# Odd mixer: the two coarsest score levels as three blocks of one square

**Trace summary.** The page is one execution under the profiler, slowest core; times in us unless marked ns, Lnnn a source line. Parts: engine busy times, 40 slices in busy tenths (PEclk is TensorE's granted clock), DMA queues, the critical chain, the costliest instruction groups (busy, mean ns, idle before and its releaser), DMA issues.

```text
span 3095.0 us, 41221 instructions
## 1 busy us (share of the span) xinstructions
PE 2980.2 (96%) x17952; PEld 1706.2 (55%) x17952; DVE 732.2 (24%) x1737; ACT 398.3 (13%) x980; POOL 251.7 (8%) x339
## 2 busy tenths in 40 slices
PE   7998999999999999899989999989999999999998
PEld 3546654444459998676647777454444444444434
DVE  1327732000046666300141000242000000000002
ACT  1114220000022222100031000131000000000001
POOL 2113310000012222200000000000000000000030
PEclk9999999999999999999999999999999999999999
DMA  9860022122132222344334443319999999999993
GB/s 359 320 253 3 15 82 82 41 102 82 41 86 60 76 76 90 109 162 181 119 116 156 162 161 113 126 55 361 359 403 384 385 403 383 384 403 384 384 403 131
DMA packets 214210, 618.59 MB, mean 200 GB/s; under 512 B 6840, under 2 KB 54168, under 8 KB 207504
## 3 DMA queue, kind: packets, MB, share of 16 engines
q1 hardware_dynamic: 206128, 594.30, 50.7%
q0 software_dynamic: 7296, 20.54, 2.0%
q10 hardware_dynamic: 608, 1.12, 0.1%
HBM read 608.67 MB, written 7.26 MB: 199 GB/s over the span
## 4 chain that ended last, share of the span: by engine, by line
PE 89%; DVE 4%; DMA 3%; issue 2%; ACT 1%; PEld 0%; PEldq 0%; POOL 0%; POOLq 0%; ACTq 0%; DVEq 0%; SPq 0%
PE ps_main L675 13%; PE ps_main L712 7%; PE ps_moe_down L3322 6%; PE ps_second L675 6%; PE ps_moe_up L3272 6%; PE ps_moe_gate L3272 6%; PE ps_main L2113 6%; PE ps_lin L1509 4%; PE ps_moe_down L3330 3%; PE ps_moe_gate L3277 3%; PE ps_moe_up L3277 3%; PE ps_second L712 3%; PE ps_main L2136 2%; PE ps_main L562 1%; PE ps_mod L1438 1%
## 5 line engine op out<-in xcount | busy, mean ns | idle before, releaser
L675 PE MATMUL ps_main<-hT,ring_buf 128*128 128x256 f32 (+2 forms) x1408 | 450.4, 481 | 6.5 <-DVE ffn_hiddenT L763 3.2
L675 PEld LDWEIGHTS ps_main<-hT,ring_buf 128*128 128x128 f32 x1408 | 264.0, 190 | 193.2 <-issue 169.4
L712 PE MATMUL ps_main<-ring_buf,ffn_hiddenT 128*128 128x512 f32 x528 | 228.9, 593 | 1.8 <-issue 1.8
L675 PE MATMUL ps_second<-hT,ring_buf 128*128 128x256 f32 (+1 forms) x896 | 194.4, 379 | 5.8 <-DMA ring_buf<-in_w_ffn_up_dram 4.6
L2113 PE MATMUL ps_main<-ring_buf,hT 128*128 128x256 f32 (+1 forms) x992 | 196.1, 352 | 0.3 <-issue 0.3
L675 PEld LDWEIGHTS ps_second<-hT,ring_buf 128*128 128x128 f32 x896 | 168.7, 192 | 32.5 <-issue 5.2
L3495 DVE TENSOR_TENSOR moe_hidden_buf<-moe_silu_buf,ps_moe_up 128x768 f32<-128x768 f32 (+1 forms) x32 | 27.3, 854 | 665.0 <-PE ps_moe_up L3277 665.0
L2113 PEld LDWEIGHTS ps_main<-ring_buf,hT 128*128 128x128 f32 x992 | 166.4, 191 | 17.8 <-issue 0.6
L712 PEld LDWEIGHTS ps_main<-ring_buf,ffn_hiddenT 128*128 128x128 f32 x528 | 99.5, 190 | 127.7 <-issue 127.6
L1509 PE MATMUL ps_lin<-ring_buf,hT 128*128 128x448 f32 (+1 forms) x384 | 133.6, 501 | 1.0 <-ACT hT L1569 1.0
L3272 PE MATMUL ps_moe_up<-ring_buf,moe_xg_buf 128*64 128x512 f32 (+1 forms) x672 | 131.8, 544 | 0.0
(11 more groups left out here) (547 smaller groups left out, 3523.9 us busy)
## 6 DMA issues: line engine op xcount, KB each, us to landing
ring_buf<-in_w_exp_down_dram SPq DMA_DIRECT2D x17, 4096.0 KB, 18.5
ring_buf<-in_w_exp_up_dram SPq DMA_DIRECT2D x16, 4096.0 KB, 18.7
ring_buf<-in_w_exp_gate_dram SPq DMA_DIRECT2D x15, 4096.0 KB, 19.9
mod_pieces<-in_mod_w_dram SPq DMA_DIRECT2D x40, 1024.0 KB, 6.6
moe_third<-in_w_exp_gate_dram SPq DMA_DIRECT2D x9, 4096.0 KB, 19.6
moe_third<-in_w_exp_up_dram SPq DMA_DIRECT2D x8, 4096.0 KB, 19.1
moe_third<-in_w_exp_down_dram SPq DMA_DIRECT2D x7, 4096.0 KB, 18.6
ring_buf<-in_odd_w_in_dram SPq DMA_DIRECT2D x40, 512.0 KB, 6.2
```

Of the source, the lines that this page charges most:

```text
L675: mm = nc.tensor.matmul(ps[:, lo:wide], view[:, k, i * P:(i + 1) * P], hT[:, k, first_col + lo:first_col + wide], start=k == 0, stop=k == ...
L712: mm = nc.tensor.matmul(ps_y[i % 2][:, h, :], hidT[:, b, i * P:(i + 1) * P], view[:, b, h * 512:(h + 1) * 512], start=first, stop=end)
```

**Starting point.**

- time, median of 3 runs: 3098.1 us (3096.65 to 3101.57)
- profiled execution: its own time, its span: 3096.89 us, 3095.0 us
- busy in the span: PE 2980.2 us (96%), DVE 732.2, ACT 398.3, POOL 251.7
- 948 to 1230 us, seven heads (282 us): PE 278.61, DVE 177.81, ACT 64.11, POOL 57.94; granted clock 1.00
- predicated copies of the merge (L2398): 96 of 128 x 256, 42.6 us, mean 444 ns
- score products (L2136, weights from the scaled keys): 384 passes of 128 x 128, mean 275 ns

**Computes.**

```python
def _chunk_gla(q, k, v, g, s0):
    ...
        G = jnp.cumsum(gc, axis=2)
        decay = jnp.exp(jnp.where(tri, G[:, :, :, None, :] - G[:, :, None, :, :], -jnp.inf))
        scores = jnp.einsum('bhik,bhjk,bhijk->bhij', qc, kc, decay)
        o = jnp.einsum('bhij,bhjv->bhiv', scores, vc) + jnp.einsum('bhik,bhkv->bhiv', qc * jnp.exp(G), s)

def _odd_mixer(h_ctx, h_lat, w_in, lower_bounds, layer, out_norm, ctx_out):
    ...
    for d, f in enumerate((f_fwd, f_bwd)):
        log_f = jnp.logaddexp(jnp.log(lb[d]), jnp.log1p(-lb[d]) + jax.nn.log_sigmoid(...))
        k = -jnp.expm1(log_f)
        dirs.append(_directional_scan(q, k, i, log_f, n_ctx, reverse=(d == 1)))
    o_lat = _gated_readout(dirs[0][1] + dirs[1][1], og[:, :, n_ctx:], out_norm)
```

**Change tried.** Three blocks in the place of two squares, and a merge that starts at level 1.

Levels 0 and 1 are written into the place of level 1: the half square of the level-1 keys of half `1 - d` with all queries, the level-1 quarter of half `d`, and the level-0 quarter that joins the halves. The place of level 0 stays empty. The mask of level 1 is made the sum of the two masks once, ahead of the heads. The merge goes over levels 1 to 7: pairs (1, 2), (3, 4), (5, 6), and 7 by itself.

```diff
+            HALF = P // 2
...
-                    for l in range(NL - 1):
+                    lo = mine(U).start
+
+                    def block(l, x, a, b):
+                        nc.tensor.matmul(ps[x * HALF:(x + 1) * HALF, 1, a * HALF:b * HALF],
+                                         kd[:, d, l, lo + x * HALF:lo + (x + 1) * HALF],
+                                         qd[:, d, l + 1, lo + a * HALF:lo + b * HALF], start=True, stop=True)
+                    block(1, 1 - d, 0, 2)
+                    block(1, d, d, d + 1)
+                    block(0, d, 1 - d, 2 - d)
+                    for l in range(2, NL - 1):
                         key = kd[:, d, l, mine(U)] if LEVELS[l] > 1 else kT_of(U)
                         nc.tensor.matmul(ps[:, l, :], key, qd[:, d, l + 1, mine(U)], start=True, stop=True)
...
-                    made_by, mine = scores_of(U), merged[:, U % 2, :, :]
+                    made_by = scores_of(U)
...
                     for r in range(ROUNDS):
-                        levels = slice(r * PLACES, (r + 1) * PLACES)
+                        levels = slice(1 + r * PLACES, min(1 + (r + 1) * PLACES, NL))
                         which = mask_table[:, UNITS[U % 4][0], levels, :]
+                        mine = merged[:, U % 2, 0:levels.stop - levels.start, :]
...
                 link_v(nc.vector.tensor_scalar(gain[:, :], gain[:, :], 0.5, None, ALU.mult))
+                link_v(nc.vector.tensor_tensor(mask_table[:, :, 1, :], mask_table[:, :, 1, :], mask_table[:, :, 0, :],
+                                               ALU.add))
```

**Forecast.** TensorE was taken to set the odd mixer's end, with VectorE's savings off the path. Overlapping blocks save 0.11 us times 32, 3.5 us, taken as about 3 us: 3095 us, 3090 to 3103 in 8 cases of 10.

**Outcome.** The kernel needs nearly the same time, 0.28% more.

The changed kernel took 3105.84 us (median of 20 runs, 3100.77 to 3115.21), the kernel before 3097.76 us (20 runs, 3089.40 to 3102.91). The ratio is 1.0028, with a 95% interval of 1.0021 to 1.0035: slower by 0.28%, where 0.1% faster was forecast.

A forecast was written before the change was run, and what follows sets the result against it.

The forecast's parts named there:

- VectorE is off the path: Odd mixer: the third copy at half width saves VectorE some 0.15 us, 32 times, or 5 us, none on the path.
- the blocks overlap in the two halves of the array: Levels 0 and 1, odd mixer: six passes take about 0.33 us instead of 0.444; 0.11 us saved, times 32, 3.5 us.
- the pace of 64-wide passes from the experts: Experts: 512-column passes with 64-wide weights in alternate halves come every 0.220 us, half of what their columns would cost alone.
- The way to slower that the forecast named: Short passes no faster than 0.111 us, no overlap: two more in 32 units, 7.1 us, 3105 us; slower by over 0.2%: 0.12.

**Why the prediction was wrong.**

**That VectorE is off the path: right.** The forecast said that TensorE sets the end in the odd mixer and that a shorter merge brings nothing. The three copies went from 1.40 to 1.25 us. With VectorE's part of the change alone, and all eight full squares computed by TensorE as before, the kernel took 3096.80 us beside 3094.47 us, a ratio of 1.0007 (0.9992 to 1.0022), and the stage of the odd mixer 356.3 us beside 356.6. The forecast passed over one wait of TensorE for VectorE in the stage, 0.5 us once; it is the same in both kernels.

**That the blocks overlap in the two halves of the array: right, and too small.** The forecast had the six passes at about 0.33 us against 0.444 us of the four that they replace. With the three blocks computed twice in a row the second set of six passes cost 0.24 us. The overlap gives 0.2 us in each of the 32 units (8 heads of 4), some 6.5 us, where 3.5 us was forecast.

**The step that failed: the sum had no term for the change of weight width itself.** It took the pace of 64-wide passes from the experts, a later stage of the program where 64-wide and 32-wide passes follow each other by the dozen, and put three blocks of it between 128-wide passes at the same pace. (That pace is 0.218 us by starts, 6.54 us for 30; the 0.220 us that was read comes from the group's duration, and the difference does not matter.) Going from 128-wide to 64-wide weights and back costs about 0.33 us, in three parts. The first narrow pass starts 0.09 us late; its weights are loaded only when it begins, and not 0.22 us ahead as in the kernel before. The first six narrow passes take 0.38 us where a second set right behind them takes 0.24, so that the next full load starts 0.14 us later than the narrow passes would need. The full passes behind then take another 0.10 us, as the first of them starts together with its load. 0.33 less 0.20 of overlap is 0.13 us; the rows of one unit give 0.12 to 0.13, and the heads, 42.66 against 42.18 us for four units, 0.12 us. That makes 3.8 us in 32 units, and the stage of the changed kernel was 3.8 and 3.9 us longer in two profiles.

The number of changes was tested by itself. With the same blocks set apart, full squares between them, there are three changes there and back in a unit instead of one, and the stage grew by 32.3 us over before, 1.01 us a unit; three times 0.33 is 0.99. And with the same six passes made from full weights the late start was gone: the 16 projection passes in front took 3.46 us again, not 3.55. So the change of width is the main cause of the loss in the stage, and it is shown. It is not the whole of the loss, as the last part of this section says.

The price of going in stood in the trace of the kernel before, in another stage, where eight full passes (L913) are followed by 64-wide ones (L918) at a granted clock of 1.00:

```profile
305.81 1.08 PEld L913 LDWEIGHTS ps_main<-even_A,ring_buf 128*128 128x128 f32 x8
306.02 1.05 PE L913 MATMUL ps_main<-even_A,ring_buf 128*128 128x128 f32 x8
307.01 0.20 PEld L918 LDWEIGHTS ps_main<-even_A,hT 128*64 128x64 f32 x4
307.01 0.44 PE L918 MATMUL ps_main<-even_A,hT 128*64 128x128 f32 x4
```

Eight passes at 0.111 us would be through at 306.91; the narrow ones start at 307.01, 0.10 us late, and their load starts with them, where that of the full passes started 0.21 us ahead.

The Trainium skill has a rule for this on the page "TensorEngine Tiling (Array Packing)", section "Tiling Modes", Key Properties: a change of the tiling mode, as against a change of the tile alone, drains TensorE. The trace of the changed kernel agrees: the first narrow load and the next full one each begin no sooner than their own pass (1087.27 and 1087.65 us). The page gives no price, and here it is about 0.33 us there and back.

**The way to slower that the forecast named was not the one that came.** It was that a short pass with its own load goes no faster than 0.111 us and that nothing overlaps, 7.1 us. With 64-wide weights six passes cost 0.24 us. It holds for 128-wide weights: with the same six passes made from full weights every pass cost 0.111 us, whatever its columns, and the stage was 6.9 us longer than before. The 3105 us of that way was close to the 3105.84 measured by chance: the stage lost 3.9 us and not 7.1, and the rest came from elsewhere.

**The loss outside the stage.** In the medians the change cost 8 us, and the stage gives 3.9 of them. Beside the runs of before whose clock is listed it cost 9.8 and 9.9 us in the means of its two sets. The changed kernel ran there at a mean granted clock of 0.9884 and 0.9888, the kernel before at 0.9902 and 0.9906. A line through all 86 runs of all kernels has 2.3 us for 0.001 of clock, so that 0.0018 makes about 4 us. At equal clock the change costs 5.8 to 6.0 us, so that some 2 us, about three standard errors, are neither in the stage nor in the clock; where they lie stays open.

What is lost to the clock lies outside the stage, which runs at 1.00 in every profile. The two profiles of the changed kernel are 11.6 and 10.5 us longer than that of the kernel before; 6.0 and 3.5 us of it lie ahead of the stage, where the programs are alike, and 1.8 and 3.1 us behind it. In one of them the clock ahead of the stage is 0.97 against 0.99 (200 to 450 us). That the lower clock belongs to the change is possible, as it came in both sets, and not shown: the changed kernel computes nothing new there, and the kernel with the three blocks computed twice, which holds the change, had 0.9900 in its four runs beside 0.9902. What makes the clock fall more often stays open.

**What to carry to other kernels.**

Half-width weights can pay on TensorE only when enough such passes stand together: here three blocks together gave back 0.20 us by overlap and paid about 0.33 us for going there and back. By these two numbers, as an estimate that no run tests, two such sets of useful blocks in a row would just have paid. Count the changes of weight width in the sequence, give each a price from a place in the trace where the weight load starts together with its pass instead of ahead of it (the kernel before had one, 0.10 us late), and only then take the pace of the narrow passes from a stage that never changes width. Saving work on an engine that no wait names was worth nothing here, so a change that buys it with TensorE's time must first show that TensorE's sequence gets no longer.

**What the hardware showed that was not expected.**

- The two halves of the array overlap almost fully at this size: six passes in 0.24 us, where the two 128-column passes among them would take 0.22 us alone, at 0.111 us each.
- A pass with 128-wide weights costs 0.111 us with 64 columns as with 128, so at this size the moving columns do not set the pace. The Trainium skill, "TensorE: Matmul & The Clock Gate", section "LDWEIGHTS (loading the stationary operand)", has the load go by the columns of the weights, 107 ns for 128 by its formula; the 0.111 us here agree. No run parts the load from another least time of a full-width pass.
- The mean granted clock of one kernel varies from 0.987 to 0.993 between runs on one core, and takes 15 us with it (3088.71 to 3103.69 us, the kernel before, 18 runs on one chip).
